# A fused DeltaNet, attention and expert kernel: a ring of ten rows instead of nine, and what pays for its memory

## The chip, the cores and the metric

One core of one Trainium2 chip runs the whole program. The metric is the device time of one execution in microseconds (us), read as the median of several runs. The kernel is in float32 throughout.

## The reference, cut to what matters

Two layers over 256 tokens of width 1024, as two tiles of 128 tokens. Layer 0 mixes tokens with a gated DeltaNet, layer 1 with a dilated-window attention. After each mixer comes a layer norm, and then a product-key expert layer, which is where most of the data is:

```python
def block(xb):                                    # 128 tokens
    qh = (xb @ w_query).reshape(t_blk, 8, 2, 128)
    sc = einsum('thcd,hckd->thck', qh, sub_keys)  # 8 heads, 2 x 128 scores
    top_s, top_i = top_k(sc, 16)
    cand_s = all 16 x 16 sums of the two halves
    best_s, pos = top_k(cand_s, 16)
    idx = the expert's number, top_i[.., 0] * 128 + top_i[.., 1] at pos
    gate = softmax(best_s)
    act = gelu(einsum('thkd,td->thk', u_tab[idx], xb))
    return einsum('thk,thkd->td', gate * act, v_tab[idx])
x = layer_norm(ALPHA * x + h, ln_mix)             # h: the mixer's output
x = layer_norm(ALPHA * x + block(x), ln_ffn)
```

So each token takes 8 heads x 16 experts = 128 rows of u and of v in each layer. A "row" below is one of these for all 128 tokens of a tile: 128 x 2048 float32 (u and v side by side), 1.05 MB. There are 4 groups (layer, tile) of 128 rows, 512 rows and 537 MB in all.

## The kernel before, in words

The work is written as a list of *steps* (kind, a, b), and each engine walks the same list and does its own part of each step, in order; engines meet only at semaphores. `opening_steps` (L100) is what runs before any expert row is fetched: the DeltaNet of tile 0, its output product, layer norm, and the choice of experts for head 0 and head 1 of group 0. `gather_steps(g)` (L159) gives, for each group, 64 *places*, one for each pair of rows; the steps of everything else (DeltaNet of tile 1 in group 0, keys, values and attention in groups 1 and 2, the other heads' queries, scores and choices) are hung into these places. `put` and `chain` hang them: `chain` takes a span in units of two places.

GpSimd (L751 to L766) issues one indirect DMA for each row into `ring`, slot `q % RING`. Before row q it waits until the indices of its head are ready (`idx_ready`) and until row q - RING was added up and its slot is free. VectorE takes the dot product of the u half with x (`dot_rows`, L1702), ScalarE makes gelu and weight of it (`row_weights`, L1265), and the v half is added up either by VectorE into `acc` (`add_rows`, L1712) or by TensorE, with a diagonal of weights, into two PSUM banks (L1068). A planner (`row_owners`, L357, with the table `COST`) decides for each row which of the two adds it. Each of these engines first takes the rows of a place and then the place's steps, so a long step holds back the rows behind it.

SyncE's queue loads the weights (2 MB slices, two buffers in `wbuf`) in the order of the steps; each load waits for the last reader of the slice before it in its buffer. The `query` step of a group's two heads takes one such slice and 32 matrix products, `sc` multiplies with the sub-keys and copies the scores into `sc`, which has two halves that alternate; `choice_steps` ("top", "best", "gates", "experts", "shares") are VectorE's part of the choice.

At the end of a group `with_residual` (L1791) adds ALPHA * x to `acc`, `summed_rows` (L1797) adds the PSUM banks, and the layer norm follows: `measured` (statistics), `scaled_rows` (L1459: 1/sqrt, then (x - mean) * rs over 1024 columns), `shifted` (L1466: four operations on 512 columns, times g and plus b, both read from PSUM). For the last group these stand after all rows, and the output's DMA (L745 to L748) follows them.

Of the kernel before, what the change touches and what calls it, by code (L numbers as in the profile page):

```python
# [12 lines left out]
P = 128  # L13
# [15 lines left out]
RING = 9  # L29
# [28 lines left out]
SMALL_LOADS = 3  # L58
# [41 lines left out]
def opening_steps():  # L100
# [18 lines left out]
    return out + choice_steps(0, (0, 0)) + [("z", 3, 0)] + choice_steps(0, (0, 1))  # L119
# [39 lines left out]
def gather_steps(g):  # L159
# [45 lines left out]
SCORES_AT = ((0, 2), (4, 5), (15, 16))  # L205
# [88 lines left out]
class Psum:  # L294
# [43 lines left out]
    "rows": (3.8, 0.0), "measured": (0.0, 1.8), "scaled_rows": (0.0, 2.9), "shifted": (0.0, 2.7),  # L338
# [6 lines left out]
    "spread": (3.8, 0.0), "mix_summed": (0.0, 3.2), "mix_scaled": (0.0, 2.9), "mix_shifted": (0.0, 2.7),  # L345
# [109 lines left out]
def yoco_deltanet_dilated_peer(nc, x_d, w_in, small_d, w_out, w_kv, w_q, a_out, w_query, sub_keys, uv_tab,  # L455
                               norms_d, const_d, out_d):
    with ExitStack() as ctx:
# [12 lines left out]
        small = sb("small", S_ALL)  # L470
# [3 lines left out]
        sc = sb("scores", 2 * SLICE)  # L474
# [5 lines left out]
        best = sb("best", P)  # L480
        pos = sb("pos", P, U32)
# [28 lines left out]
        arena = sb("arena", 14 * D)  # L510

        cw = small[:, S_CONV:S_AB]
# [3 lines left out]
        normw = small[:, S_NORMW:S_ALL]  # L516
# [36 lines left out]
        oaT = part(13 * D, D)  # L553
# [133 lines left out]
        def _(eng):  # L687
# [4 lines left out]
            def small_loads():  # L692
                eng.dma_start(small[:, :], small_d).then_inc(loaded_small, 16)
                eng.dma_start(consts[:, C_TRI:C_ALL], const_d[:, C_TRI:C_ALL]).then_inc(loaded_small, 16)
                eng.dma_start(norm_rows[0:16, :], norms_d).then_inc(loaded_small, 16)
# [52 lines left out]
            eng.wait_ge(stored, 16 * TILES)  # L748
# [21 lines left out]
        def _(eng):  # L770
# [133 lines left out]
            def half_mixed(layer, t, f):  # L904

                last, source = ("aoT", oaT) if layer else ("oT", oT)
# [192 lines left out]
        def _(eng):  # L1099
# [66 lines left out]
            def sc_out(g, n):  # L1166
# [3 lines left out]
                if turn >= 2:  # L1170
                    eng.wait_ge(idx_ready, 2 * (turn - 1))
                first = (at % 2) * SLICE + part.start * P
                copy_out(("sc", g, n), sc[:, first:first + cols], ps.bank("sc", g, n)[:, 0:cols])

            def gates(g, n):
# [3 lines left out]
                eng.activation(gate[:, at:at + count * TOPK], best[:, first * TOPK:(first + count) * TOPK],  # L1179
# [15 lines left out]
            def turned(t, f, n):  # L1195
                out = k_heads(t, t, f, n, 0, HALF) if n < 3 else qT[:, (n - 6) * HALF * P:(n - 5) * HALF * P]
# [18 lines left out]
            def step(kind, a, b):  # L1215
# [46 lines left out]
                elif kind == "heads":  # L1262
                    copy_out(("aoT", a, b), half(oaT, b))
# [52 lines left out]
        def _(eng):  # L1316
# [29 lines left out]
            def values(t):  # L1346
# [9 lines left out]
                did(tt(z3, z3, normw.unsqueeze(1).to_broadcast([P, HEADS, P]), ALU.mult))  # L1356
# [102 lines left out]
            def scaled_rows(t):  # L1459

                xt = xtile(t)
                rsqrt(mv[:, 1:2], 1, rs_t[:, 8:9], 1.0, LN_EPS)
                did(eng.tensor_scalar(xt, xt, mv[:, 0:1], rs_t[:, 8:9], ALU.subtract, ALU.mult))
                did.wait()

            def shifted(which, layer, t):  # L1466

                for i in range(4):
# [5 lines left out]
                    tt(xs, xs, ps.bank(*key), ALU.add if i >= 2 else ALU.mult).then_inc(ps.sem_taken(*key), 1)  # L1474
# [40 lines left out]
            def top(g, n):  # L1515
# [3 lines left out]
                top16([(sc[:, (i % 8) * P:(i % 8 + 1) * P], topv[:, i % 4 * TOPK:(i % 4 + 1) * TOPK],  # L1519
                        topi[:, i % 4 * TOPK:(i % 4 + 1) * TOPK]) for i in range(2 * first, 2 * (first + count))])  # L1520

            def best_of(g, n):
# [11 lines left out]
                top16([(cand[:, i * wide:(i + 1) * wide], best[:, (first + i) * TOPK:(first + i + 1) * TOPK],  # L1534
                        pos[:, (first + i) * TOPK:(first + i + 1) * TOPK]) for i in range(count)])

            def gates(g, n):
# [3 lines left out]
                mine = slice(first * TOPK, first * TOPK + k)  # L1541
# [170 lines left out]
            def add_rows(g, i):  # L1712

                for q in pair_rows(BATCHES * g + i, "vector"):
# [186 lines left out]
```

## Time and profile before

| | us |
|---|---|
| median of 3 runs (lowest, highest) | 1849.72 (1848.19, 1851.91) |
| the profiled execution: its time | 1847.96 |
| its span, first to last instruction | 1846.2 |
| busy in it: TensorE, VectorE, GpSimd, ScalarE | 1449.7, 1341.3, 671.4, 525.9 |
| rows (queue q0): bytes | 536.90 MB |
| weights and other (queue q1): bytes | 150.21 MB |

The page divides the span into 40 slices of 46 us and gives for each the busy share of every engine in tenths, the busy share of the 16 DMA engines and the GB/s they moved. A wait is put down to the instruction that released it. "PEclk" is TensorE's granted clock as a share of 2.4 GHz.

### The profile page before, as it was taken

How to read it: one execution, taken by the hardware profiler on the slowest of the kernel's cores; microseconds unless marked ns; L12 is line 12 of the kernel's file. 1: busy time of each engine (PE TensorE's matmuls, PEld its weight loads, DVE VectorE, ACT ScalarE, POOL GpSimd, SP SyncE). 2: the span in 40 equal slices, each digit the busy share in tenths (PEclk: the TensorE clock that was granted, in tenths of full speed). 3: DMA queues.
4: the chain of work that ended last, by engine and by line, in shares of the span. 5: the costliest groups of instructions: out<-in, count | busy, mean ns of one | idle time of the engine just before them, and what ended most of it. 6: DMA issues, size and time to landing. Idle time of an engine off the chain costs nothing. (4 is left out here: it accounts for less than half of the span.)

```text
span 1846.2 us, 16284 instructions
## 1 busy us (share of the span) xinstructions
PE 1449.7 (79%) x4942; PEld 808.2 (44%) x4942; DVE 1341.3 (73%) x2936; ACT 525.9 (28%) x1428; POOL 671.4 (36%) x516
## 2 busy tenths in 40 slices
PE   8978857987986987697888788778889688776754
PEld 7766535554533633443344353444344344332211
DVE  2644369798888876685677896487677888778677
ACT  2311124332322221341342322152143133232321
POOL 0000033544443433352244433245235343554551
PEclk9999878998997898799888889989899889897977
DMA  4331199999999999999999999999999999999995
GB/s 182 134 130 54 52 383 388 417 410 422 397 423 420 421 425 424 421 415 424 423 400 424 418 422 426 423 382 412 427 421 417 423 419 422 421 418 417 421 422 213
DMA packets 87094, 688.16 MB, mean 373 GB/s; under 512 B 9680, under 2 KB 9936, under 8 KB 12768
## 3 DMA queue, kind: packets, MB, share of 16 engines
q0 software_dynamic: 73728, 536.90, 70.5%
q1 hardware_dynamic: 13280, 150.21, 19.6%
q8 instruction: 41, 0.67, 0.1%
q14 instruction: 45, 0.37, 0.0%
HBM read 686.03 MB, written 1.05 MB: 372 GB/s over the span
## 5 line engine op out<-in xcount | busy, mean ns | idle before, releaser
L764 POOL DMA_INDIRECT ring<-peer_uv,idx x512 | 671.2, 1311 | 1143.9 <-PE banks L1079 535.9
L1079 PE MATMUL banks<-ring,diag 128*128 128x512 f32 x1236 | 657.3, 682 | 217.8 <-ACT diag L1287 196.6
L1709 DVE CUSTOM_DVE_ANT_0 ring<-ring,x_rows 128x1024 f32<-128x1024 f32 x512 | 613.0, 1223 | 252.0 <-DMA ring<-peer_uv,idx 248.8
L1079 PEld LDWEIGHTS banks<-ring,diag 128*128 128x128 f32 x1236 | 253.7, 216 | 561.3 <-issue 274.3
L959 PE MATMUL banks<-wbuf,xT 128*128 128x512 f32 x576 | 279.9, 646 | 60.5 <-DMA wbuf<-shared_w_kv 33.6
L1722 DVE SCALAR_TENSOR_TENSOR acc<-ring,wts,acc 128x1024 f32<-128x1024 f32 x199 | 255.3, 1283 | 20.7 <-ACT wts L1276 12.2
L1271 ACT ACTIVATE gel<-dots 128x2 f32<-128x2 f32 x256 | 51.7, 202 | 674.2 <-DVE dots L1709 673.9
L787 PE MATMUL banks<-xT,wbuf 128*128 128x128 f32 (+1 forms) x1344 | 205.6, 317 | 15.8 <-DMA wbuf<-peer_w_query 14.4
L959 PEld LDWEIGHTS banks<-wbuf,xT 128*128 128x128 f32 x576 | 117.3, 207 | 211.3 <-issue 143.4
L787 PEld LDWEIGHTS banks<-xT,wbuf 128*128 128x128 f32 x1344 | 193.3, 202 | 37.1 <-issue 16.2
L1105 ACT ACTIVATE arena<-banks 128x512 f32<-128x512 f32 (+2 forms) x128 | 74.6, 598 | 334.0 <-PE banks L959 230.8
L1276 ACT ACTIVATE wts<-gel,gate 128x1 f32<-128x1 f32 x512 | 134.2, 287 | 8.4
L1287 ACT ACTIVATE diag<-consts,wts 128x128 f32<-128x128 f32 x309 | 124.1, 402 | 32.3 <-PE banks L1079 22.4
L787 PEld LDWEIGHTS banks<-arena 128*128 128x128 f32 x656 | 84.3, 202 | 26.3 <-issue 15.0
L787 PE MATMUL banks<-arena 128*128 128x128 f32 x656 | 86.7, 287 | 9.0 <-DVE arena L1320 8.9
L777 PE MATMUL banks<-consts,arena 128*128 128x128 f32 x264 | 42.2, 293 | 41.1 <-DVE arena L1320 37.3
L777 PEld LDWEIGHTS banks<-consts,arena 128*128 128x128 f32 x264 | 32.6, 149 | 62.5 <-DVE arena L1320 44.1
L1747 DVE TENSOR_SCALAR ring<-ring,small 128x256 f32<-128x256 f32 x24 | 7.4, 350 | 60.3 <-ACT ring L1105 60.3
L1320 DVE TENSOR_TENSOR arena<-arena,consts 128x128 f32<-128x128 f32 (+1 forms) x60 | 19.7, 367 | 34.3 <-ACT arena L1105 28.3
L914 PE MATMUL banks<-wbuf,arena 128*128 128x512 f32 x96 | 42.2, 594 | 1.4 <-ACT arena L1105 1.4
L1709 DVE DVE_READ_ACCUMULATOR2_ANT dots<- 128x1 f32 x512 | 42.4, 83 | 0.0
L1105 ACT ACTIVATE queries_t<-banks 128x512 f32<-128x512 f32 (+1 forms) x17 | 9.7, 572 | 112.8 <-PE banks L787 112.8
(145 smaller groups left out, 959.3 us busy)
## 6 DMA issues: line engine op xcount, KB each, us to landing
wbuf<-shared_w_kv SPq DMA_DIRECT2D x24, 2048.0 KB, 12.3
wbuf<-peer_w_query SPq DMA_DIRECT2D x15, 2048.0 KB, 14.3
wbuf<-attn_w_q SPq DMA_DIRECT2D x12, 2048.0 KB, 13.2
wbuf<-dn_w_in SPq DMA_DIRECT2D x8, 2048.0 KB, 8.6
ring<-peer_uv,idx POOLq DMA_INDIRECT x512, 14.7
wbuf<-attn_w_out SPq DMA_DIRECT2D x4, 2048.0 KB, 12.0
ring<-dn_w_out SPq DMA_DIRECT2D x2, 2048.0 KB, 15.4
sub_keys_t<-peer_sub_keys SPq DMA_DIRECT2D x16, 256.0 KB, 8.0
```

Of the source, the lines that this page charges most:

```text
L764: eng.indirect_dma_start(row(q), None, uv_tab[g // 2], bass.IndirectOffsetOnAxis(ap=idx[:, at:at + 1], axis=0))\
L777: ins = eng.transpose(bank[:, i * P:i * P + rows], src, ident[0:rows, 0:rows])
L787: ins = eng.matmul(bank[:, i * cols:(i + 1) * cols], lhsT=a, rhs=b, start=n == 0, stop=n == len(terms) - 1)
L914: ins = eng.matmul(ps.bank(*key), lhsT=head(source, k), rhs=w[:, k, :], start=k == 0, stop=k == KB - 1)
L959: ins = eng.matmul(ps.bank(*key), lhsT=xTb(k, t), rhs=w[:, k, :], start=k == 0, stop=k == KB - 1)
L1079: ins = eng.matmul(banks[:, c * SLICE:(c + 1) * SLICE], lhsT=diag[:, at:at + P], rhs=row(q)[:, D + c * SLICE:D + (c + 1) * SLICE], start=f ...
L1105: eng.activation(out, ps.bank(*key) if in_ is None else in_, func).then_inc(ps.sem_taken(*key), 1)
L1271: did(eng.activation(gel[:, k:k + 2], dots[:, k:k + 2], ACT.Gelu))
L1276: ins = eng.activation(wts[:, k + e:k + e + 1], gel[:, k + e:k + e + 1], ACT.Copy, scale=mine[:, e:e + 1])
L1287: eng.activation(diag[:, at:at + P], ident, ACT.Copy, scale=wts[:, k + e:k + e + 1]).then_inc(diag_ready, 1)
L1709: eng.tensor_tensor_reduce(up, up, xtile(g % 2), 1.0, 0.0, ALU.mult, ALU.add, dots[:, k:k + 1]).then_inc(dotted, 1)
L1722: ins = eng.scalar_tensor_tensor(acc[:, :], down, w, acc[:, :], ALU.mult, ALU.add)
```

## The change

Two things are new, and several others make room for them in the on-chip memory (a row of the ring is 8 KB in each partition):

- the ring has ten slots;
- head 1 of group 0 is chosen not in the opening but in places 0 to 4 of group 0, between the first rows.

Room: `sc` has one half instead of two, so a score copy now waits for the choice of the turn before it, and the `query`/`sc` steps move from places (4, 5) and (15, 16) to (13, 14) and (29, 30); in group 0 the first `sc` moves from place 2 to 5, and the choice after it from places 4 to 11 into 6 to 11. `best` and `pos` hold two heads instead of eight. The small inputs lie in a part of the ring that the opening uses (with one DMA more, for the DeltaNet's norm weights). The attention's output `oaT` lies in the buffers of keys that are no longer read (with one wait more on ScalarE).

Less work: `acc` begins with ALPHA * x ahead of the first row of a group on VectorE, and `with_residual` is gone; `scaled_rows` keeps only the 1/sqrt, and `shifted` subtracts the mean and multiplies by rs within its four operations. The output is stored in halves of 512 columns, each as soon as its last operation is done.

```diff
-RING = 9
+RING = 10
-SMALL_LOADS = 3
+SMALL_LOADS = 4
...
-    return out + choice_steps(0, (0, 0)) + [("z", 3, 0)] + choice_steps(0, (0, 1))
+    return out + choice_steps(0, (0, 0)) + [("z", 3, 0)]
...
-        put(SCORES_AT[n - 1], [("query", g, n), ("sc", g, n)])
+        put((0, 5) if g == 0 and n == 1 else SCORES_AT[n - 1], [("query", g, n), ("sc", g, n)])
+    if g == 0:
+        chain(choice_steps(0, (0, 1)), 0.0, 2.0)
     for n in range(1, 4):
-        chain(choice_steps(g, n), 8 * n - 6.5 + 0.5 * (n == 1), 8 * n - 2.3)
+        chain(choice_steps(g, n), 8 * n - 6.5 + 0.5 * (n == 1) + 1.0 * (g == 0 and n == 1), 8 * n - 2.3)
...
-SCORES_AT = ((0, 2), (4, 5), (15, 16))
+SCORES_AT = ((0, 2), (13, 14), (29, 30))
...   (COST: "scaled_rows" and "mix_scaled" from 2.9 to 2.1)
-        sc = sb("scores", 2 * SLICE)
+        sc = sb("scores", SLICE)
-        best = sb("best", P)
-        pos = sb("pos", P, U32)
+        best = sb("best", 2 * TOPK)
+        pos = sb("pos", 2 * TOPK, U32)
-        arena = sb("arena", 14 * D)
+        arena = sb("arena", 13 * D)
+        small = ring[:, 8 * D + 6 * D + 64:8 * D + 6 * D + 64 + S_NORMW]
-        oaT = part(13 * D, D)
+        oaT = (kT1[:, 0:D], kT0[:, 0:D])
...
-                wait_normed(eng, "ffn", 1, t)
-                eng.dma_start(out_d[t * P:(t + 1) * P, :], xtile(t)).then_inc(stored, 16)
+                for s in range(2):
+                    eng.wait_ge(*ps.taken("gb", "ffn", 1, t, 2 + s))
+                    cols = slice(s * SLICE, (s + 1) * SLICE)
+                    eng.dma_start(out_d[t * P:(t + 1) * P, cols], xtile(t)[:, cols]).then_inc(stored, 16)
...
-                if turn >= 2:
-                    eng.wait_ge(idx_ready, 2 * (turn - 1))
-                first = (at % 2) * SLICE + part.start * P
+                if turn:
+                    eng.wait_ge(idx_ready, 2 * turn)
+                first = part.start * P
...
             def turned(t, f, n):
+                if (t, f, n) == (1, 0, 0):
+                    eng.wait_ge(*ps.full("mix", 1, 0, 1))
...
             def scaled_rows(t):
-                xt = xtile(t)
                 rsqrt(mv[:, 1:2], 1, rs_t[:, 8:9], 1.0, LN_EPS)
-                did(eng.tensor_scalar(xt, xt, mv[:, 0:1], rs_t[:, 8:9], ALU.subtract, ALU.mult))
-                did.wait()
...
-                    tt(xs, xs, ps.bank(*key), ALU.add if i >= 2 else ALU.mult).then_inc(ps.sem_taken(*key), 1)
+                        ins = eng.scalar_tensor_tensor(xs, xs, rs_t[:, 8:9], ps.bank(*key), ALU.mult, ALU.add)
+                    else:
+                        ins = eng.scalar_tensor_tensor(xs, xs, mv[:, 0:1], ps.bank(*key), ALU.subtract, ALU.mult)
+                    ins.then_inc(ps.sem_taken(*key), 1)
...
-                        ins = eng.scalar_tensor_tensor(acc[:, :], down, w, acc[:, :], ALU.mult, ALU.add)
                     else:
-                        ins = eng.tensor_scalar(acc[:, :], down, w, None, ALU.mult)
-                    ins.then_inc(vector_rows, 1)
+                        did(eng.tensor_scalar(acc[:, :], xtile(g % 2), ALPHA, None, ALU.mult))
+                        did.wait()
+                    eng.scalar_tensor_tensor(acc[:, :], down, w, acc[:, :], ALU.mult, ALU.add).then_inc(vector_rows, 1)
...
-            def with_residual(g):
-                eng.wait_ge(vector_rows, group_rows(g, "vector"))
-                did(eng.scalar_tensor_tensor(acc[:, :], xtile(g % 2), ALPHA, acc[:, :], ALU.mult, ALU.add))
-                did.wait()
```

The planner's two lists, worked out from `gather_steps` and `COST`: VectorE adds 31, 65, 65 and 42 rows of the four groups before, and 24, 63, 63 and 43 after. The last three rows of group 3 are VectorE's in both.

## Rows read from the trace of the kernel before

**Rows 1.** The page, part 2: DMA share and GB/s of 40 slices.

```profile
DMA  4331199999999999999999999999999999999995
GB/s 182 134 130 54 52 383 388 417 410 422 397 423 420 421 425 424 421 415 424 423 400 424 418 422 426 423 382 412 427 421 417 423 419 422 421 418 417 421 422 213
```

**Rows 2.** Windows: length, engines' busy us, granted clock, DMA share, GB/s.

```profile
240.00:250.00 10.00, 4.37 (x19) 3.58 (x18) 8.89 (x29) 3.83 (x7) 3.06 (x4) 0.69 1.02 430
...
305.00:325.00 20.00, 14.97 (x48) 8.12 (x49) 18.90 (x54) 8.49 (x21) 5.20 (x5) 0.83 0.88 333
325.00:385.00 60.00, 50.92 (x236) 32.94 (x235) 50.11 (x114) 18.56 (x61) 28.42 (x23) 0.94 1.01 422
385.00:410.00 25.00, 24.36 (x95) 13.50 (x94) 24.10 (x51) 13.16 (x36) 14.84 (x11) 1.00 1.00 401
...
460.00:480.00 20.00, 20.00 (x69) 10.69 (x68) 18.25 (x45) 8.88 (x24) 8.47 (x9) 0.95 0.98 364
...
785.00:800.00 15.00, 14.60 (x55) 8.22 (x54) 12.43 (x39) 12.00 (x22) 5.62 (x6) 0.95 1.00 395
...
940.00:965.00 25.00, 21.00 (x66) 10.63 (x65) 18.45 (x38) 12.33 (x31) 11.88 (x11) 0.93 0.99 387
...
1225.00:1255.00 30.00, 27.61 (x117) 16.74 (x118) 25.57 (x65) 22.39 (x45) 11.20 (x10) 0.94 0.93 344
...
1405.00:1410.00 5.00, 5.00 (x22) 3.05 (x21) 1.00 (x5) 1.22 (x5) 2.81 (x3) 1.00 0.96 370
...
1700.00:1710.00 10.00, 8.79 (x20) 3.67 (x19) 9.65 (x30) 3.18 (x12) 4.97 (x4) 0.94 0.98 390
...
1820.00:1830.00 10.00, 7.71 (x14) 2.89 (x15) 7.48 (x11) 2.32 (x10) 0.00 (x0) 0.83 0.21 87
```

**Rows 3.** Waits, whole span: what GpSimd's row issues waited for.

```profile
POOL ring L764 <- PE banks L1079: 535.9, 252, 17.1
POOL ring L764 <- DVE acc L1722: 287.0, 78, 16.0
```

**Rows 4.** Row DMAs from issue to landing, in 300:325, 1230:1255 and 660:680.

```profile
DMA to landing us min/median/max: 5.9/7.7/13.8
...
DMA to landing us min/median/max: 7.7/8.7/10.3
...
DMA to landing us min/median/max: 24.8/33.6/38.9
```

**Rows 5.** Timeline around the first rows: start, length, instruction, idle before and releaser.

```profile
232.96 1.07 POOL L764 DMA_INDIRECT ring<-peer_uv,idx  x1 [232.51 <-DVE idx L1586]
...
257.30 1.22 DVE L1709 CUSTOM_DVE_ANT_0 ring<-ring,x_rows 128x1024 f32<-128x1024 f32 x1 [5.54 <-DMA ring<-peer_uv,idx]
...
259.47 1.94 POOL L764 DMA_INDIRECT ring<-peer_uv,idx  x1 [15.49 <-DVE acc L1724]
...
290.33 63.01 SPq L715 DMA_DIRECT2D wbuf<-dn_w_out  x2
```

**Rows 6.** Timeline of the end, from the last row's dot product on.

```profile
1829.43 4.06 DVE L1722 SCALAR_TENSOR_TENSOR acc<-ring,wts,acc 128x1024 f32<-128x1024 f32 x3
...
1833.53 1.23 DVE L1794 SCALAR_TENSOR_TENSOR acc<-x_rows,acc 128x1024 f32<-128x1024 f32 x1
1834.79 1.22 DVE L1320 TENSOR_TENSOR x_rows<-acc,banks 128x1024 f32<-128x1024 f32 x1
...
1839.73 0.81 DVE L1463 TENSOR_SCALAR x_rows<-x_rows,mv,rs_t 128x1024 f32<-128x1024 f32 x1
1840.58 2.48 DVE L1320 TENSOR_TENSOR x_rows<-x_rows,banks 128x512 f32<-128x512 f32 x4
1843.13 0.34 SPq L747 DMA_DIRECT2D out<-x_rows  x1
```

**Rows 7.** Groups of instructions: the mixer's sum (whole span); query products (232:330).

```profile
L1486 DVE SCALAR_TENSOR_TENSOR x_rows<-x_rows,banks 128x512 f32<-128x512 f32 x8 | 5.3, 683 | 19.6 <-PE banks L914 19.6
...
L787 PE MATMUL banks<-xT,wbuf 128*128 128x128 f32 x128 | 17.7, 309 | 5.6 <-DMA wbuf<-peer_w_query 5.6
```

More of the change, by code:

```diff
@@ L337 @@
     "top": (0.0, 6.8), "best": (0.0, 5.1), "gates": (0.0, 1.6), "experts": (0.0, 4.5), "shares": (0.0, 0.7),
-    "rows": (3.8, 0.0), "measured": (0.0, 1.8), "scaled_rows": (0.0, 2.9), "shifted": (0.0, 2.7),
+    "rows": (3.8, 0.0), "measured": (0.0, 1.8), "scaled_rows": (0.0, 2.1), "shifted": (0.0, 2.7),
     "keys": (3.0, 0.0), "after_keys": (0.0, 1.4), "scaled": (0.0, 5.0), "betas": (0.6, 0.0),
@@ L344 @@
     "begun": (7.0, 0.0), "finished": (7.0, 0.0), "normed": (3.8, 10.0),
-    "spread": (3.8, 0.0), "mix_summed": (0.0, 3.2), "mix_scaled": (0.0, 2.9), "mix_shifted": (0.0, 2.7),
+    "spread": (3.8, 0.0), "mix_summed": (0.0, 3.2), "mix_scaled": (0.0, 2.1), "mix_shifted": (0.0, 2.7),
     "mixed": (2.2, 0.0),
@@ L469, in yoco_deltanet_dilated_peer @@
         consts = sb("consts", C_ALL)
-        small = sb("small", S_ALL)
+        normw = sb("normw", P)
         norm_rows = sb("norm_rows", SLICE)
@@ L515, in yoco_deltanet_dilated_peer @@
         dtb = small[:, S_DTB:S_NORMW]
-        normw = small[:, S_NORMW:S_ALL]
         def part(first, cols):
@@ L692, in small_loads @@
             def small_loads():
-                eng.dma_start(small[:, :], small_d).then_inc(loaded_small, 16)
+                eng.dma_start(small, small_d[:, 0:S_NORMW]).then_inc(loaded_small, 16)
+                eng.dma_start(normw[:, :], small_d[:, S_NORMW:S_ALL]).then_inc(loaded_small, 16)
                 eng.dma_start(consts[:, C_TRI:C_ALL], const_d[:, C_TRI:C_ALL]).then_inc(loaded_small, 16)
@@ L904, in half_mixed @@
             def half_mixed(layer, t, f):
-                last, source = ("aoT", oaT) if layer else ("oT", oT)
+                last, source = ("aoT", oaT[t]) if layer else ("oT", oT)
                 eng.wait_ge(*ps.taken(last, t, f))
@@ L1178, in gates @@
                 at = (g % 2) * P + first * TOPK
-                eng.activation(gate[:, at:at + count * TOPK], best[:, first * TOPK:(first + count) * TOPK],
+                eng.activation(gate[:, at:at + count * TOPK], best[:, first % 2 * TOPK:(first % 2 + count) * TOPK],
                                ACT.Exp).then_inc(gx_out, count)
@@ L1262, in step @@
                 elif kind == "heads":
-                    copy_out(("aoT", a, b), half(oaT, b))
+                    copy_out(("aoT", a, b), half(oaT[a], b))
             def row_weights(g, i):
@@ L1355, in values @@
                 z3 = zs[t].rearrange("p (h d) -> p h d", h=HEADS)
-                did(tt(z3, z3, normw.unsqueeze(1).to_broadcast([P, HEADS, P]), ALU.mult))
+                did(tt(z3, z3, normw[:, :].unsqueeze(1).to_broadcast([P, HEADS, P]), ALU.mult))
             def scaled(t, f):
@@ L1518, in top @@
                 eng.wait_ge(*ps.taken("sc", g, n))
-                top16([(sc[:, (i % 8) * P:(i % 8 + 1) * P], topv[:, i % 4 * TOPK:(i % 4 + 1) * TOPK],
+                top16([(sc[:, (i % 4) * P:(i % 4 + 1) * P], topv[:, i % 4 * TOPK:(i % 4 + 1) * TOPK],
                         topi[:, i % 4 * TOPK:(i % 4 + 1) * TOPK]) for i in range(2 * first, 2 * (first + count))])
@@ L1533, in best_of @@
                 did.wait()
-                top16([(cand[:, i * wide:(i + 1) * wide], best[:, (first + i) * TOPK:(first + i + 1) * TOPK],
-                        pos[:, (first + i) * TOPK:(first + i + 1) * TOPK]) for i in range(count)])
+                top16([(cand[:, i * wide:(i + 1) * wide], best[:, (first + i) % 2 * TOPK:((first + i) % 2 + 1) * TOPK],
+                        pos[:, (first + i) % 2 * TOPK:((first + i) % 2 + 1) * TOPK]) for i in range(count)])
             def gates(g, n):
@@ L1540, in gates @@
                 k = count * TOPK
-                mine = slice(first * TOPK, first * TOPK + k)
+                mine = slice(first % 2 * TOPK, first % 2 * TOPK + k)
                 hs = slice(first, first + count)
@@ L1790, in _, with summed_rows @@
                 step(*st)
[L1791 removed]
+            def summed_rows(g):
                 eng.wait_ge(vector_rows, group_rows(g, "vector"))
[L1794 to L1797 removed]
                 eng.wait_ge(tensor_rows, group_rows(g, "tensor"))
```

5 lines of the change are left out of this document (1 added, 4 removed).

## The prediction

> **What bounds the kernel now.** I read the 40 slices first [rows 1]: five slices of 46 us with DMA shares of 1 to 4 tenths (the opening), then 9 tenths or more to the end, mostly at 415 to 427 GB/s. So the first row's issue at 232.96 us [rows 5] starts a stage that is bound by the DMA engines: until 1820 us they are never done for long. The long waits of GpSimd's row issues (535.9 us for TensorE's additions, 287.0 us for VectorE's) [rows 3] are no loss by themselves: they are the time for which the ring is full. Where a stretch moves 422 GB/s the ring is deep enough; at that rate a row of 1.05 MB takes 2.48 us.
>
> Next I looked for the stretches that move less [rows 2]. Against 422 GB/s (325 to 385 us) each loses length x (1 - rate / 422):
>
> - A, 305 to 325 us, 333 GB/s: 4.2 us
> - B, 385 to 410, 401 GB/s: 1.2 us
> - C, 460 to 480, 364 GB/s: 2.7 us
> - D, 785 to 800, 395 GB/s: 1.0 us
> - E, 940 to 965, 387 GB/s: 2.1 us
> - F, 1225 to 1255, 344 GB/s: 5.5 us
> - G, 1405 to 1410, 370 GB/s: 0.6 us
> - H, 1700 to 1710, 390 GB/s: 0.8 us
>
> Sum: 18.1 us. In these holes a row lands a median of 7.7 us (A) and 8.7 us (F) after its issue, against 33.6 us in a stretch where rows and weight slices queue up [rows 4]: the queue has run nearly empty, since TensorE and VectorE release rows too slowly for a while. In A VectorE is busy 18.90 of 20 us, in B and C TensorE 24.36 of 25 and 20.00 of 20 [rows 2].
>
> Last comes the end [rows 2, 6]. From 1820 us the DMA engines run dry (87 GB/s), the last dot product is done at 1829.43, and then VectorE works alone to the output's DMA at 1843.13, 3.1 us before the end of the span. All of that is on the path, as is the opening.
>
> **The change, part by part.**
>
> *The tenth slot.* Where the DMA engines are saturated it brings nothing: the slot is filled and waits in the queue. Where they run dry, one more row had been queued when the slow stretch began, which is worth at most 2.48 us once for each hole, until the ring is full again. Capped at that, the holes give 2.48 (A) + 1.2 + 2.48 (C) + 1.0 + 2.1 + 2.48 (F) + 0.6 + 0.8 = 13.1 us; the other end is 0, if the adding engines, not the depth, decide all of a hole. I take the full 2.48 for the deep holes A, C and F, 7.4 us, since after each the stage is DMA-bound again and what was queued earlier stays won. For D, E, G and H, 4.5 us together, I take half, 2.2 us: their rates are 6 to 12% under 422, and part of such a dip is not emptiness. B is weighed with the moved steps.
>
> *Head 1 between the rows.* Its choice needs 10 us of VectorE after head 0's. Before, this stood ahead of the first dot product, yet the DMA moved 430 GB/s meanwhile [rows 2]: nine rows and two slices of 2 MB were queued. VectorE then waited for rows, 5.54 us for one of them [rows 5]. So the move can't gain in the first 50 us; it fills idle time, and frees the first slots a few us earlier than 259.47 [rows 5]. What it can help is A, by about the time that VectorE comes to place 5 earlier. I reckon 1 us there: after row 3 lands at 257.3, VectorE still has the rest of the choice (some 7 us), 7 dot products of 1.2 and some 4 additions of 1.28 ahead of it, 21 us, and reaches the end of place 4 at about 278 instead of 279. Behind it the two-head choice begins at place 6, not 4, and its last third (experts, 4.5 us) falls behind place 9. That is 0 to 5 us less in front of A. On ScalarE two more table loads come into the rows; it is busy 8.49 of 20 us in A, so they hide, and would cost one row's delay of some 2.6 us if it were not.
>
> *The moved queries.* Each is a slice of 2.1 MB (4.97 us of DMA) and, for 128 products in two queries, 17.7 / 2 = 8.9 us of TensorE [rows 7]. The totals stay. In group 0 the load at 290.33 [rows 5] was released by the query at place 4. It goes to about place 13, and A loses 4.97 us of work for the DMA engines: with as much idle time as before, A would be that much longer. Against it stand the 2.48, the 1 and up to 4.5 us of VectorE, and 8.9 us of TensorE that no longer stand at place 4, just ahead of additions for which all issues of A waited. I let these cancel and keep the 2.48. The query that goes from place 15 to 29 arrives at about 410 us (65 rows are issued by then, 8 of them in flight), when TensorE has been busy for 24.36 of 25 us: B may grow by the part of 8.9 us that the queue (8 us, plus 2.48) doesn't cover, 0 to 6 us. I take B as 1.5 us worse. In groups 1 and 2 both places lie among weight slices, where rows take over 20 us to land, and in group 3 among rows alone: nothing. The seven rows that the planner gives to TensorE in group 0 cost it some 15 us of 350; the planner moved them to where VectorE now has the choice, which is where TensorE waited for weights of rows. 0, and at worst a part of A.
>
> *The new waits.* The score copy waits for indices that are ready four or more places ahead; behind it on ScalarE are rows' weights, so a late choice would hold everything. In group 0 the gap is two places (experts at 3, sc at 5). 0. The wait of `turned` is for a product finished 12 places before. 0. GpSimd's queue: row 16 needs head 1's indices (place 3) and slot 6, which place 3 frees too: 0 to 2 us of a full queue, so 0.
>
> *Residual first.* Before, a group has one tensor_scalar, n - 1 additions and the residual; after, one tensor_scalar and n additions. The sum is the same except at the end, where the residual's 1.26 us (1833.53 to 1834.79) [rows 6] leave the path.
>
> *The layer norm.* 0.85 us (1839.73 to 1840.58) go. The four operations after it take 2.48 us as tensor_tensor, 0.62 each [rows 6]; as scalar_tensor_tensor on the same shapes the mixer's sum shows 0.683 [rows 7]. So 0 to 0.25 us more, I take 0.2. On the path twice, in the opening and at the end: 0.65 each. Six more stand among rows, hidden by the DMA engines.
>
> *The output in halves.* The second DMA has half the bytes: 0.262 MB at 422 GB/s is 0.62 us less. The bounds are 0 and half of the 3.1 us. I take 0.6.
>
> *The small inputs.* One more issue on SyncE, some 0.45 us, ahead of weights that aren't needed until much later: 0, at worst 0.45 in the opening.
>
> **The sum.** Opening 0.65; end 1.26 + 0.65 + 0.6 = 2.5; holes 7.4 + 2.2 - 1.5 = 8.1. Together 11.3 us. The profiled execution took 1847.96 (span 1846.2, 1.76 around it), so 1836.7; it was 1.76 us below the median of the runs, 1849.72, and of this median I forecast 1838.4.
>
> **A rule that gives another result.** The steady rate is 422 GB/s whether a row takes 12 or 34 us to land. The Trainium skill (DMA: Bandwidth & Descriptors, Where 436 GB/s comes from) puts the ceiling of the ports at 435 GB/s, but says that between the chip's main memory and the on-chip memory some 358 GB/s per core bind. The trace contradicts the 358. By the 435 a deeper queue could still find 3%, 47 us of 1587; that is the third rival, which is worked out below from a row instead.
>
> **The rivals.**
>
> *Only the ends gain.* The holes are as long as the engines are slow. For it: TensorE's 20.00 of 20 us in C. Against it: the stage is saturated again after each hole, so a deeper queue must carry something over. 1849.72 - 3.2 = 1846.5.
>
> *Slower: group 0 runs dry.* The 4.97 us of cover leave A and nothing stands in for them, since VectorE still needs over 4.97 us a place there (18.90 of 20 us busy), and TensorE, with more rows and the query at place 29, opens B by its whole 6 us. From the point on where places 6 to 16 take more than the queue of ten rows, 25 us, over their DMA time, it decides: +4.97 - 2.48 in A, +6 in B, up to +3 at place 13 for the query there, no gain elsewhere, less 3.2 at the ends. +8.3: 1858. Against it: TensorE loses 8.9 us ahead of A.
>
> *A higher steady rate.* 240 to 250 us, with the deepest queue, moves 430 GB/s [rows 2]. Were the whole stage to do that with ten rows, 1587 x (1 - 422 / 430) = 29.5 us and the ends: 1817. Against it: the stretch with landings of 33.6 us shows no more than its neighbours, and the rows of the ring are already deep there.
>
> That the tenth slot isn't used at all (indices or GpSimd late, so that nine stay in flight) gives the same as the first rival, 1846.5.
>
> **How the numbers follow.** Forecast 0.70; only the ends (with the unused slot) 0.15; slower 0.10; higher rate 0.05. This kernel's measurement tells some 0.2%, 3.7 us, from no change. The first rival lies within it, and I leave it 0.14 for "same" with the thin edge of the forecast; slower holds 0.10; faster 0.76. The forecast's own range, from the bounds of the holes (0 to 13.1, A better by up to 4 more) and B (0 to 6 worse), is 1831 to 1845. For 8 in 10 it is 1830 to 1848, with the first rival inside.
>
> **What would show it.** The rate from 305 to 325 near 400 or more, landings of over 10 us in the holes; F losing about 3 us, not 5.5; the stretch around 410 us lower than 401 GB/s if the moved query bites; the first issue at about 232.3 us; from the last dot product's end to the end of the span some 14.3 us instead of 16.8. It is wrong if the sum of the holes stays at 18 us, or if a new one opens in group 0 between 330 and 420 us.

## The result and the profile after

The kernel after takes 1871.89 us (median of 4 runs, 1870.44 to 1873.82) against 1848.95 for the kernel before in the same runs (1846.06 to 1851.91): a ratio of 1.0132, 95% interval [1.0120, 1.0144]. It is slower by 1.3%. The forecast was 1838.4 us, faster by 0.6%.

The profiled execution took 1870.72 us, with a span of 1868.9; before, the span was 1846.2. The page's part 2 of the kernel after (40 slices, now of 46.7 us, TensorE's granted clock, the DMA engines' busy share, GB/s), to be laid beside [rows 1]:

```profile
PEclk9999887998998888888988888888899888898976
DMA  5340299999999999998999999999999999999995
GB/s 194 119 161 20 79 421 374 396 421 422 416 422 421 421 413 416 363 415 355 388 421 422 421 419 426 380 400 394 366 411 420 422 422 422 421 421 422 422 421 240
```

A saturated stage looks as it did, 421 to 422 GB/s. What is new are low slices in the middle: 363 and 355 in group 1 (slices 17 and 19, counted from 1), 380, 400, 394 and 366 in group 2 (26 to 29). Before, slices 17 and 19 had 421 and 424, and 26 to 29 had 423, 382, 412 and 427.

A ruler for the rest are the four sums that end the groups (`x_rows<-acc,banks`) and the first row's issue:

| us | opening | group 0 | group 1 | group 2 | group 3 | from last sum to end |
|---|---|---|---|---|---|---|
| before | 232.96 | 385.0 | 445.9 | 445.3 | 325.7 | 11.41 |
| after | 228.38 | 387.6 | 461.0 | 457.8 | 324.0 | 10.16 |
| difference | -4.6 | +2.6 | +15.1 | +12.5 | -1.7 | -1.25 |

The lengths of the groups are of one profile each. Groups 1 and 2 lose 27.6 us, more than the whole difference of 22.7. The waits of the kernel after over the whole span say who was late (engine and line, waited for: us in all, times, longest):

```profile
POOL ring L769 <- PE banks L1084: 540.2, 252, 20.7
POOL ring L769 <- DVE acc L1731: 329.5, 73, 21.8
...
DVE ring L1715 <- DMA ring<-peer_uv,idx: 151.8, 110, 6.2
DVE arena L1327 <- ACT arena L1110: 133.5, 15, 21.3
```

and of the kernel before, the line that answers to the last one:

```profile
DVE arena L1320 <- ACT arena L1105: 28.3, 5, 7.9
```

GpSimd waits longer for VectorE's additions than in [rows 3], and VectorE waits 105 us longer for ScalarE's copies into `arena`. Those copies are products of TensorE, the keys, values and queries of the attention. The first two of these waits in group 1, in the timeline of the kernel after (start, us busy, engine and operation, idle time before it and its releaser):

```profile
719.74 9.04 PE L792 MATMUL banks<-xT,wbuf 128*128 128x128 f32 x64 [1.99 <-DMA wbuf<-peer_w_query]
...
728.62 3.60 PE L964 MATMUL banks<-wbuf,xT 128*128 128x512 f32 x8
...
732.25 1.24 SPq L718 DMA_DIRECT2D wbuf<-attn_w_q  x2
732.31 1.08 ACT L1110 ACTIVATE arena<-banks 128x512 f32<-128x512 f32 x2 [2.90 <-PE banks L964]
732.94 0.49 DVE L1327 TENSOR_TENSOR arena<-arena,consts 128x128 f32<-128x128 f32 x2 [19.91 <-ACT arena L1110]
...
733.85 2.67 DVE L1731 SCALAR_TENSOR_TENSOR acc<-ring,wts,acc 128x1024 f32<-128x1024 f32 x2
735.40 1.93 POOL L769 DMA_INDIRECT ring<-peer_uv,idx  x1 [20.33 <-DVE acc L1731]
...
741.69 6.39 PE L964 MATMUL banks<-wbuf,xT 128*128 128x512 f32 x8 [9.04 <-DMA wbuf<-attn_w_q]
...
753.14 0.49 DVE L1327 TENSOR_TENSOR arena<-arena,consts 128x128 f32<-128x128 f32 x2 [14.32 <-ACT arena L1110]
...
755.49 1.93 POOL L769 DMA_INDIRECT ring<-peer_uv,idx  x1 [15.88 <-DVE acc L1731]
```

Read it as a chain. At place 13 TensorE does 9.04 us of query products (the trace lists the step's 32 products as 64 instructions), and only then the second half of the attention's slice (3.60 us). ScalarE copies that, and VectorE's `rotated` step of place 14 has stood at the head of its queue for 19.91 us. All its additions stand behind it in order; the first of them starts at 733.85, and only that lets GpSimd issue a row, after 20.33 us of nothing. The query's slice has also used a turn of the two buffers in `wbuf`: the load of the next attention slice is issued at 732.25, and TensorE waits 9.04 us for it, so VectorE stands still again, for 14.32 us. In the kernel before this query stands at place 15, and only the rotation of the attention's last slice depends on products behind it:

```profile
734.12 9.55 PE L787 MATMUL banks<-xT,wbuf 128*128 128x128 f32 x64 [4.37 <-DMA wbuf<-peer_w_query]
...
752.51 0.50 DVE L1320 TENSOR_TENSOR arena<-arena,consts 128x128 f32<-128x128 f32 x2 [6.89 <-ACT arena L1105]
```

One wait of 6.89 us, which the ring covers. The windows of the kernel after over these stretches (length, busy us of TensorE, its weight loads, VectorE, ScalarE and GpSimd, clock, DMA share, GB/s):

```profile
305.00:325.00 20.00, 18.59 (x68) 10.18 (x68) 19.18 (x47) 8.14 (x20) 7.37 (x8) 0.95 0.82 308
...
340.00:350.00 10.00, 10.00 (x42) 5.91 (x41) 1.16 (x2) 4.95 (x17) 3.74 (x4) 1.00 0.82 286
...
715.00:735.00 20.00, 15.67 (x81) 11.55 (x79) 2.00 (x5) 2.25 (x6) 0.08 (x1) 0.88 1.00 406
735.00:755.00 20.00, 13.31 (x34) 6.58 (x35) 5.54 (x11) 2.25 (x6) 3.90 (x2) 0.74 0.77 316
...
1205.00:1215.00 10.00, 10.00 (x34) 5.10 (x33) 3.29 (x7) 2.25 (x6) 1.07 (x1) 1.00 0.74 281
```

From 715 to 755 us VectorE is busy for 2.00 + 5.54 = 7.5 of 40 us. The queue of ten rows carries the DMA engines through the first 20 us (406 GB/s) and not through the next (316, a loss of 20 x (1 - 316 / 422) = 5.0 us). There are four pairs of such waits: 19.91 and 14.32, 16.25 and 12.19 in group 1, 21.34 and 12.14, 16.03 and 12.30 in group 2.

### The profile page after: what moved, and what is told of

Its sections match the earlier page's. It is cut to its first block and busy times, and to the rows that moved or that the text cites. A ratio compares the mean times of both kernels' runs of the same rounds, so it can differ in the third digit from the quotient of the medians.

```text
span 1868.9 us, 16378 instructions
## 1 busy us (share of the span) xinstructions
PE 1460.5 (78%) x4982; PEld 812.1 (43%) x4982; DVE 1322.9 (71%) x2918; ACT 529.5 (28%) x1439; POOL 676.1 (36%) x516
## 5 line engine op out<-in xcount | busy, mean ns | idle before, releaser
L1084 PE MATMUL banks<-ring,diag 128*128 128x512 f32 x1276 | 664.9, 671 | 196.4 <-ACT diag L1294 168.1
L1084 PEld LDWEIGHTS banks<-ring,diag 128*128 128x128 f32 x1276 | 258.6, 213 | 545.2 <-issue 284.5
L964 PE MATMUL banks<-wbuf,xT 128*128 128x512 f32 x576 | 285.5, 653 | 84.5 <-DMA wbuf<-shared_w_kv 43.6
L1731 DVE SCALAR_TENSOR_TENSOR acc<-ring,wts,acc 128x1024 f32<-128x1024 f32 x193 | 247.4, 1282 | 55.8 <-ACT wts L1283 47.1
L1294 ACT ACTIVATE diag<-consts,wts 128x128 f32<-128x128 f32 x319 | 128.2, 402 | 42.4 <-PE banks L1084 32.1
L1327 DVE TENSOR_TENSOR arena<-arena,consts 128x128 f32<-128x128 f32 (+1 forms) x60 | 19.7, 367 | 133.9 <-ACT arena L1110 133.5
L792 PEld LDWEIGHTS banks<-arena 128*128 128x128 f32 x656 | 84.4, 202 | 28.6 <-issue 16.1
L1753 DVE TENSOR_SCALAR ring<-ring 128x256 f32<-128x256 f32 x24 | 7.4, 349 | 58.6 <-ACT ring L1110 58.6
## 6 DMA issues: line engine op xcount, KB each, us to landing
ring<-peer_uv,idx POOLq DMA_INDIRECT x512, 16.1
wbuf<-attn_w_out SPq DMA_DIRECT2D x4, 2048.0 KB, 11.3
sub_keys_t<-peer_sub_keys SPq DMA_DIRECT2D x16, 256.0 KB, 11.3
```

The costliest lines, as they stand in the source:

```text
L792: ins = eng.matmul(bank[:, i * cols:(i + 1) * cols], lhsT=a, rhs=b, start=n == 0, stop=n == len(terms) - 1)
L964: ins = eng.matmul(ps.bank(*key), lhsT=xTb(k, t), rhs=w[:, k, :], start=k == 0, stop=k == KB - 1)
L1084: ins = eng.matmul(banks[:, c * SLICE:(c + 1) * SLICE], lhsT=diag[:, at:at + P], rhs=row(q)[:, D + c * SLICE:D + (c + 1) * SLICE], start=f ...
L1294: eng.activation(diag[:, at:at + P], ident, ACT.Copy, scale=wts[:, k + e:k + e + 1]).then_inc(diag_ready, 1)
```

## The experiments

Every ratio below is against the kernel before on the same chip, with its 95% interval. The kernel before took 1846.88 to 1851.47 us on the chips used here, so experiments timed on different chips are compared by their ratios ("0.1 points" is 0.1% of before, 1.85 us). "Kernel 7" is the kernel of experiment 7, and so on. Group lengths are of one profile each; the kernel before and that of experiment 4 have the same schedule in group 0 and differ there by 5.3 us, which bounds what one profile can tell of it; in groups 1 and 2 kernels with the same places differ by 1 to 2 us.

**1. Queries back in their early places, in the kernel after.**

```diff
-SCORES_AT = ((0, 2), (13, 14), (29, 30))
+SCORES_AT = ((0, 2), (4, 12), (15, 30))
+FIRST_SCORES_AT = ((0, 5), (13, 14), (29, 30))      # group 0
```

> The changed kernel, but in groups 1 to 3 the query step is back at places 4 and 15, and only the score copy (sc) stays late, at places 12 and 30; group 0 is as changed. Theory Q (the query at places 13 and 29 stands on TensorE ahead of key and value slices whose result VectorE's rotation waits for; VectorE stands, no row is released, the DMA engines run dry): group 1 falls from 461.0 us to some 445 or less (before: 445.9) and group 2 from 457.8 to 445 or less, VectorE's waits of 12 to 21 us for ScalarE's copies in the slices are gone but for one of about 7 in each half, and the time is 1870 - 15 - 13 = 1843 or less. Theory R (ten rows in the queue ahead of each weight slice make the slices land later, so the slices starve wherever the query stands): groups 1 and 2 stay at 455 to 460 us, and the time at some 1868.

1846.67 us, 0.9977 [0.9962, 0.9991]. Groups 446.1 and 445.8, and VectorE's waits for the copies into `arena` are 32.8 us in 6 instead of 133.5 in 15. Both spans of lost time are gone with ten slots in place and with one half of `sc` and its late copies.

**2. Only this move, in the kernel before.**

```diff
-SCORES_AT = ((0, 2), (4, 5), (15, 16))
+SCORES_AT = ((0, 2), (13, 14), (29, 30))
```

> The kernel before (nine rows, scores in two halves), with nothing changed but the places of the query and score steps, (13, 14) and (29, 30) for (4, 5) and (15, 16). Theory Q: groups 1 and 2 lose as much as in the changed kernel or a little more, 15 and 13 us (445.9 to 461 and 445.3 to 458), plus what a tenth row would have covered, so 1849 + 28 to 35, some 1880. Theory R: they stay at 445 to 448, the time at 1849 to 1853.

1884.16 us, 1.0185 [1.0165, 1.0206]; groups 461.5 and 460.0, 393.9 in group 0. The loss is made with nine slots and none of the other edits. The waits show the same line as after:

```profile
DVE arena L1320 <- ACT arena L1105: 132.2, 16, 18.9
```

**3. Nine slots in the kernel after.**

```diff
-RING = 10
+RING = 9
```

> The changed kernel with nine slots instead of ten, everything else as changed. What the tenth slot is worth: by the prediction's rule one row of 2.48 us for each stretch in which the queue runs empty; the changed kernel has some twelve of these (two in group 0, five each in groups 1 and 2), so 12 to 30 us slower than the changed kernel, 1884 to 1902. If depth is worth nothing: 1872. Theory R would have it faster than the changed kernel, 1850 to 1870, since the slices stand behind fewer rows.

1882.34 us, 1.0181 [1.0152, 1.0209]. The tenth slot gives about 9 us back there (0.49 points between the ratios; 10.5 us between the medians 1882.3 and 1871.9, timed on different occasions), by the profiles 6.3 in group 0 and 3.5 in group 2. A deeper ring does not cause the loss: with nine it is greater.

**4. The ends alone, in the kernel before.** Nine slots, old places.

```diff
+                        did(eng.tensor_scalar(acc[:, :], xtile(g % 2), ALPHA, None, ALU.mult))
...
-            def with_residual(g):
...
-                did(eng.tensor_scalar(xt, xt, mv[:, 0:1], rs_t[:, 8:9], ALU.subtract, ALU.mult))
...
-                eng.dma_start(out_d[t * P:(t + 1) * P, :], xtile(t)).then_inc(stored, 16)
+                    eng.dma_start(out_d[t * P:(t + 1) * P, cols], xtile(t)[:, cols]).then_inc(stored, 16)
```

> The kernel before with the lighter arithmetic alone: acc begins with ALPHA * x, mean and rs are folded into the layer norm's four operations, and the output is stored in halves. The prediction's terms: 0.65 us in the opening, 2.5 us from the last sum to the end of the span (11.4 to 10.2 of this is seen from summed_rows on, as in the changed kernel, and 1.26 before it). So 3.2 us less than before, 1846; groups 1 and 2 unchanged at 445 to 446 us. If the opening's 4.6 us that the changed kernel gained came from this too, the first row is issued at 228.4 instead of 233.0, and the time is some 1842; if it is the clock that TensorE was granted in the opening, the first row's issue varies by some 3 us from run to run with the speed of its first matrix products.

1844.03 us, 0.9974 [0.9960, 0.9989]. From the last sum to the end 10.13 us instead of 11.41. Its group 0 took 390.3 us in the profile, against 385.0 before; none of its edits explains that.

**5. Experiment 1 with nine slots.**

```diff
-RING = 10
+RING = 9
```

> The kernel with the early queries (places 4 and 15, scores at 12 and 30, in groups 1 to 3) with nine slots instead of ten. In the changed kernel the tenth slot was worth 10.5 us (1882.3 against 1871.9), 6 of it in group 0. If the depth is worth as much here, this kernel takes 1857; by the prediction's rule (2.48 us for each deep stretch that runs empty, of which the kernel with ten slots still has three: around 320, 345 and 1240 us) 1846.7 + 7 = 1854; if group 1 and 2 show 445 to 446 us in both and group 0 the same, the tenth slot is worth nothing here, and the time is 1847.

1852.4 us, 1.0031 [1.0020, 1.0042], so with the queries early the tenth slot is worth 0.54 points by the ratios, 10 us, and 5.7 us by the medians (the two were timed on different occasions). Groups 1 and 2 are 445.9 and 445.4, the same as with ten. Group 0 is 393.2 against 386.5.

**6 and 7. The early queries in group 0 too (6), and head 1's choice back in the opening (7), where the choice of heads 2 and 3 begins at place 4 again.**

```diff
-FIRST_SCORES_AT = ((0, 5), (13, 14), (29, 30))
+FIRST_SCORES_AT = ((0, 5), (6, 12), (15, 30))       # 6
+FIRST_SCORES_AT = ((0, 2), (4, 12), (15, 30))       # 7
...
-    return out + choice_steps(0, (0, 0)) + [("z", 3, 0)]
+    return out + choice_steps(0, (0, 0)) + [("z", 3, 0)] + choice_steps(0, (0, 1))   # 7
```

> The kernel with the early queries, with group 0's moved too: queries at places 6 and 15, scores at 12 and 30, for (13, 14) and (29, 30). Theory Q for group 0 (the query at 13 stands on TensorE ahead of a step of the DeltaNet that VectorE waits for, 9.2 us at 348 us in the changed kernel, and so opens the stretch around 345 us): that stretch's loss of 3 us goes, group 0 falls from 386.5 by about 3 us, the time from 1846.7 to 1844. Rival: the stretch at 305 to 320 us is bound by TensorE and VectorE together, and 9 us of TensorE at place 6 make it longer by as much or more: 1847 to 1852.

> As the kernel with the early queries in all groups (group 0: queries at 4 and 15, scores at 12 and 30), but head 1 is chosen in the opening, as before the change, and the choice of heads 2 and 3 starts at place 4 again. This measures the move of head 1 with ten slots and the lighter arithmetic in both. By the prediction's reckoning the move is worth 1 to 5 us in the stretch around 315 us: this kernel would then be 1 to 5 us slower than the one with head 1 between the rows (1844 to 1847), some 1849. If the move is worth nothing: 1845 to 1847.

1843.61 us, 0.9986 [0.9977, 0.9995], and 1843.23 us, 0.9984 [0.9975, 0.9993]. Head 1 between the rows, with what comes with it in group 0 (its first query at place 6 instead of 4, its first score copy at 5 instead of 2, the next choice from place 6 instead of 4), brings nothing that can be measured. Nor does the ten-slot kernel with good places beat the ends alone (0.9974): the intervals overlap. The holes are still there. Windows of kernel 7:

```profile
295.00:325.00 30.00, 25.04 (x79) 13.06 (x78) 28.60 (x77) 16.16 (x37) 9.49 (x9) 0.86 0.83 317
...
1225.00:1255.00 30.00, 29.92 (x124) 17.69 (x123) 24.19 (x60) 19.29 (x38) 12.23 (x11) 0.94 0.89 332
```

The second is F of the prediction, 344 GB/s before, 332 now: 6.4 us lost with ten slots where nine lost 5.5. The order isn't a finding: where the schedule is that of kernel 7 or nearly, the stretch loses 4.0 us with nine slots (kernel 9, 366 GB/s from 1240 to 1270 us) and 4.3 with ten (kernel 11, 362 from 1230 to 1260). But in neither pair does the tenth slot take 2.48 us off it.

**8. The query products cut to an eighth.** In the kernel after, groups 1 and 2: products or turn of the buffers? This kernel leaves seven eighths of these products out, so it chooses other experts there and gives another output; the number of rows and their size stay.

```diff
+                blocks = 1 if g in (1, 2) and n in (2, 3) else KB
-                ... for k in range(KB)]
+                ... for k in range(blocks)]
```

> The changed kernel; the query steps at places 13 and 29 of groups 1 and 2 multiply only the first of eight blocks of 128 columns (some 1.1 instead of 8.9 us of TensorE each), while their weight slice is loaded and waited for as in the changed kernel. It tells which half of theory Q is the price: the time of the products, or the slice that takes a turn of the two buffers ahead of the key and value slices. If the products are the price: groups 1 and 2 fall to 447 to 450 us, VectorE's four waits of 12 to 21 us shrink by some 8 each. If the slice's turn and landing are: the groups stay at 455 to 460, the waits at 10 to 20.

1861.8 us, 1.0080 [1.0061, 1.0098]. The timeline of group 1, place 13 and behind:

```profile
724.72 1.16 PE L792 MATMUL banks<-xT,wbuf 128*128 128x128 f32 x8 [1.98 <-DMA wbuf<-peer_w_query]
...
730.04 0.49 DVE L1328 TENSOR_TENSOR arena<-arena,consts 128x128 f32<-128x128 f32 x2 [8.42 <-ACT arena L1111]
...
740.93 5.76 PE L965 MATMUL banks<-wbuf,xT 128*128 128x512 f32 x8 [11.18 <-DMA wbuf<-attn_w_q]
...
751.74 0.49 DVE L1328 TENSOR_TENSOR arena<-arena,consts 128x128 f32<-128x128 f32 x2 [15.83 <-ACT arena L1111]
```

With 1.16 us of products instead of 9.04, the first wait falls from 19.91 to 8.42 us; the second, behind the late slice, stays (15.83). Groups 449.6 and 453.1: of the 27.6 us, 11.4 + 4.7 = 16.1 are the products. The other 11.5 are got by subtraction: the slice's turn and landing, with what the last 1.16 us of products cost. No run moves the slice alone.

**9 and 10. Kernel 7 with nine and with eight slots.**

```diff
-RING = 10
+RING = 9      # 9
+RING = 8      # 10
```

> The kernel with all queries early and head 1 in the opening (1843.2 with ten slots), with nine slots. What the tenth slot is worth where no query stands among the slices: if 5.7 us as with group 0's late queries, 1849; if the slot only repays what the late queries of group 0 cost, 1843 to 1845, and groups 1 and 2 unchanged at 445 to 446 us.

> The same with eight slots: the slope of the depth. By the prediction's rule each slot is worth 2.48 us for each deep stretch, linearly: twice the difference between nine and ten. If the worth of depth falls off once the queue outlasts most stalls of the engines, the step from eight to nine is much larger than that from nine to ten: 8 to 20 us against 0 to 5, so some 1855 to 1865.

1854.21 us, 1.0015 [1.0003, 1.0027], and 1871.96 us, 1.0124 [1.0110, 1.0138]. A slot's price, as a share of before: the tenth 0.31 points (5.8 us), the ninth 1.09 (20 us). Kernel 11 below, timed together with kernel 9 and equal to kernel 7 but for one query, is 5.7 us faster than kernel 9. Group 0: 385.6, 391.4 and 405.9 us with ten, nine and eight; group 1: 446.1, 447.2, 445.9; group 2: 444.7, 445.1, 449.9.

**11. The last query one place later.** Groups 1 to 3, kernel 7.

```diff
-SCORES_AT = ((0, 2), (4, 12), (15, 30))
+SCORES_AT = ((0, 2), (4, 12), (16, 30))
```

> The kernel with all queries early and head 1 in the opening, ten slots; the last query of a group at place 16 instead of 15, so behind the last slice of the first half on TensorE. Theory Q: VectorE's wait of 5 to 12 us for that slice's copy, once in groups 1 and 2, goes; the stretch behind it (785 to 800 us) was bound already, so 1 to 3 us in each group at most: 1839 to 1843. Rival: the 9 us then stand ahead of the first head's scores, whose chain over all engines is the bound of the stretch, and it is 0 to 5 us slower.

1848.48 us, 0.9982 [0.9971, 0.9993], the same as kernel 7. The waits did go: VectorE waits for ScalarE's copies into `arena` 27.8 us in 5 in kernel 7 and 7.7 us in 4 here. But groups 1 and 2 are 445.5 and 445.0 us, against 446.1 and 444.7. A single wait of this length was covered by the queue of rows, as in the kernel before, so that taking it away brings nothing. Between places 15 and 16 there is nothing to choose.

**12. DeltaNet's steps begin later in group 0.** Kernel 7.

```diff
-DELTA_AT = (2.6, 23.8)
+DELTA_AT = (5.0, 23.8)
```

> The kernel with all queries early and head 1 in the opening, ten slots, and in group 0 the DeltaNet's steps of tile 1 start at place 10 instead of 5 (and so stand a fifth denser up to the same last place). In that kernel the stretch from 295 to 325 us moves 317 GB/s (7.5 us lost) with VectorE busy 28.6 of 30 us: the choice of heads 2 and 3 and the DeltaNet's first steps meet there. If VectorE's pile of work is the cause, the stretch goes back to over 390 GB/s and the time falls by 4 to 7 us against before's ratio of 0.9984, to 0.995 or 0.996, less what the denser rest loses around 395 and 460 us (1 to 4 us). If the loss only moves to where the denser steps stand, the ratio stays at 0.998.

1838.04 us (1836.35 to 1839.56), 0.9944 [0.9926, 0.9962]: faster than both kernels. The windows:

```profile
295.00:325.00 30.00, 22.64 (x72) 11.65 (x72) 27.59 (x63) 17.17 (x42) 15.31 (x12) 0.90 1.01 421
385.00:410.00 25.00, 23.99 (x104) 14.30 (x103) 22.97 (x41) 12.41 (x34) 12.34 (x11) 1.00 1.02 423
455.00:480.00 25.00, 25.00 (x110) 15.14 (x109) 24.25 (x54) 11.35 (x32) 13.47 (x10) 0.99 0.96 379
```

From 295 to 325 us: 421 GB/s instead of 317, and twelve rows issued instead of nine. VectorE is busy just as long (27.59 and 28.60 us) and has fewer instructions (63 and 77): larger ones, rows, in place of the mixer's small ones. Hole A was a pile-up of the choice of heads 2 and 3 and DeltaNet's first steps, in the places from which the ring's slots come free. That it piles up on VectorE is read from its 28.60 us of 30; the edit moves DeltaNet's steps on every engine, so it doesn't show this by itself. Part of it comes back as 379 GB/s (2.6 us) from 455 us on; group 0 is 380.8 us, from 385.6.

## Why the prediction was wrong

**The failed step is one clause of "the moved queries".** It read: "In groups 1 and 2 both places lie among weight slices, where rows take over 20 us to land, and in group 3 among rows alone: nothing." It measured +27.6 us. Experiments 1 and 2 show it from both sides: moved back, the loss goes (446.1, 445.8); moved alone, it comes (461.5, 460.0, which is 30.3 us more than before). The clause took the state of the DMA queue (deep) as a measure of what a moved step can do. But a deep queue is a store of ten rows at most, 25 us, and it has to be filled again by the engine that frees slots. To price the step one has to list what stands behind it on its engine, and who waits for that: on TensorE the rest of the slice, for that ScalarE, for that VectorE's `rotated`, behind that VectorE's additions (65 of the group's 128 rows, 63 in the kernel after). At place 13 the slices 6 and 7 and their rotations follow at once, at place 29 the slices 1 to 3 of the second half. At places 15 and 16 only the last slice's rotation follows. All of that was to be seen in `attend_steps`, where `rotated` is put one place behind its slice, and in the 9.55 us that the query took at place 15.

Two parts of that price were not in the sum at all: the 8.9 us of TensorE were worked out, and held against group 0's holes alone; the slice's turn in the two buffers, what is left of experiment 8 (11.5 us), was counted nowhere.

The rival "slower: group 0 runs dry" had the right kind of mechanism and sign, with the wrong place: group 0 lost 2.6 us, which is less than its 5.3 us between profiles of one schedule, and 1858 was still 14 us too fast.

**The tenth slot: size.** With the queries early (experiment 1) the kernel is 3 to 4 us faster than before, where 11.3 were forecast, so this term is too large as well. Forecast 7.4 + 2.2 us over seven holes in all four groups. Measured 5.8 us (experiments 7 and 9), up to 10 (the kernel after and 3; 1 and 5), most of it in group 0. The rule "2.48 us once for each hole" fails outside group 0: F loses 4.0 us with nine slots (kernel 9) and 6.4 or 4.3 with ten (kernels 7 and 11), and with good places group 1 differs by 0.2 to 1.1 us and group 2 by 0.4 between nine and ten. The cap of 2.48 us is no cap either: A and C alone were to give 5.0, and the ninth slot's 20 us, 14.5 of them in group 0, are far above that.

**D and E.** In kernel 7 these dips are nearly gone (418 and 420 GB/s in the windows of 395 and 387 [rows 2]), 3.1 us by the prediction's reckoning, and group 1 is no shorter: 446.1 us, before 445.9. A shortfall read as length x (1 - rate / 422) of single windows is no gain until the group's length shows it; the lost time turned up elsewhere in the group.

**Head 1 between the rows.** Forecast at 1 to 5.5 us inside A, let cancel with the moved load. With its own shifts in group 0 it measures 0 (experiments 6 and 7). A itself was no better: 308 GB/s (333 before), where "near 400 or more" was the sign of being right.

**B.** Forecast 1.5 us worse. The window from 385 to 410 us shows 421 GB/s instead of 401. What suffered in group 0 is place 13, 340 to 350 us at 286 GB/s (3.2 us), a place where the sum had nothing and only a rival had 3 us. A new hole between 330 and 420 us was one of the prediction's own signs of being wrong, and it came. The query makes it: with group 0's query at place 6 (kernel 6) the stretch moves 421 GB/s, in kernel 1, which differs only in having group 0's queries at 13 and 29 and the first of their copies at 14, 313. Group 0 gains only 0.8 us by it, less than two profiles of one schedule differ, as more is lost from 300 to 330 us, ahead of it: 330 GB/s instead of 352, 6.5 us instead of 5.0.

**The ends.** Right in size: 2.5 us forecast, 1.25 behind the last sum, and the residual's 1.26 us [rows 6] ahead of it, which no longer stands between the last addition and the sum. The end in the timeline of the kernel after:

```profile
1854.65 4.05 DVE L1731 SCALAR_TENSOR_TENSOR acc<-ring,wts,acc 128x1024 f32<-128x1024 f32 x3
...
1858.74 1.22 DVE L1327 TENSOR_TENSOR x_rows<-acc,banks 128x1024 f32<-128x1024 f32 x1
...
1863.68 1.40 DVE L1479 SCALAR_TENSOR_TENSOR x_rows<-x_rows,mv,banks 128x512 f32<-128x512 f32 x2
1865.01 1.40 DVE L1477 SCALAR_TENSOR_TENSOR x_rows<-x_rows,rs_t,banks 128x512 f32<-128x512 f32 x2
1865.77 0.99 SPq L752 DMA_DIRECT2D out<-x_rows  x2
```

Four operations now take 2.73 us from the first one's start (1863.68) to the last one's end (1866.41), against 2.48 [rows 6]: 0.25 more where 0.2 was taken. From the last output operation's end (1866.41) to the end of the span 2.5 us are left.

**The opening.** Forecast 0.65, measured 4.6 in the one pair of profiles, more than the layer norm's 0.85 us can give. Of these, 1.6 us come in the first products and 1.7 in the mixer's products (both below), which the change doesn't touch. Behind the mixer's products, where the layer norm stands, 1.1 us are gained. Kernels 9, 10 and 11 have the same opening and issue their first row at 235.90, 228.42 and 236.37 us: one pair of profiles can't measure a term of 0.65.

**The higher steady rate.** It didn't come: the nine slices before the last show 420 to 422 GB/s.

What stays open: experiment 9 has the ends and nine slots and takes 1.0015, experiment 4 the same with the old places and takes 0.9974. So by these ratios what made room for the tenth slot (one half of `sc`, the later copies, the moved queries of kernel 9, the planner's list) costs some 0.4 points, 7.6 us, about what the slot gives back; each of the two ratios is uncertain by 0.12 to 0.15 points. Which of these it is, no run separates, and the two profiles don't show it in the groups, whose sum differs by 1.8 us (1605.9 and 1607.8).

## What to carry to other kernels

Before a step is moved along an in-order queue, write down what stands behind it in the new place on every engine, down to the instruction that frees the buffer which the transfers need, and count its share of any buffer rotation as well as its own time; a deep transfer queue hides one wait of its own length and not two in a row (here 19.91 us at 406 GB/s, then 14.32 us at 316). A deeper ring pays where single pile-ups empty it, not everywhere that a rate dips, and taking the pile-up apart can bring as much without any memory: one start time (DeltaNet's) brought 0.40 points between kernels 7 and 12, the tenth slot 0.31 between 9 and 7, which the intervals don't tell apart. Make the room for it without moving work ahead of something that others wait for.

## What the runs showed of the chip

The opening varies by more than any edit made to it: by 8.1 us in the first row's issue between the profiles of kernels 7 and 11, whose openings issue the same instructions. Its first 32 products of 128x256 took 8.71 us before, 7.14 after, 7.15 in kernel 7 and 10.07 in kernel 11. In the timeline of the kernel after:

```profile
11.65 7.14 PE L792 MATMUL banks<-xT,wbuf 128*128 128x256 f32 x32 [1.59 <-DMA wbuf<-dn_w_in]
```

and of kernel 11:

```profile
12.35 10.07 PE L791 MATMUL banks<-xT,wbuf 128*128 128x256 f32 x32 [2.22 <-DMA wbuf<-dn_w_in]
```

The granted clock reads 1.00 over both, so the rows don't show it as the cause; what paces these products stays open. For the second stretch the clock does answer. From 180 to 200 us, where the mixer's 16 products took 10.21 us before and 8.52 after, the window of the kernel before is

```profile
180.00:200.00 20.00, 14.14 (x30) 6.49 (x31) 5.21 (x16) 2.21 (x5) 0.00 (x0) 0.74 0.00 1
```

and that of the kernel after

```profile
180.00:200.00 20.00, 15.89 (x38) 7.45 (x39) 4.39 (x12) 2.17 (x4) 0.00 (x0) 0.83 0.00 0
```

with a mean granted clock of 0.74 and 0.83, a part of each window at the lower of the two levels (1.2 of 2.4 GHz). Over the 16 products alone it is 0.70 (10.21 us) and 0.83 (8.52 us). The next 16 of the same shape take 7.13 us at 1.00 in both kernels, and 10.21 x 0.70 and 8.52 x 0.83 both give 7.1. Ahead of the products TensorE had little to do: from 184.00 to 186.28 us of the kernel before it was busy for 1.11 us, at a clock of 0.50.

The steady rate of 421 to 422 GB/s is the same with ten slots as with nine, and in four of the last five full slices of kernel 10 with eight (the fifth has 404). The Trainium skill (DMA: Bandwidth & Descriptors, Where 436 GB/s comes from) has a port ceiling of 435 GB/s and some 358 GB/s between main and on-chip memory for one core. The steady rate stays some 3% under the first and is above the second. The section gets the second by dividing a memory stack's 716 GB/s between two cores; here one core runs, and no run of this case has a second one beside it.
